# Cached forget logarithms fetched and summed earlier, the second sequence's V pages in the weight ring

## The chip, the cores and the metric

The kernel runs on one core of a Trainium2 chip. The time is device microseconds of one execution of the whole program. Engines are named as in the profile: PE is TensorE (matmuls), PEld its weight loads, DVE VectorE, ACT ScalarE, POOL GpSimd, SP the engine that here only issues DMAs. DMAs are issued by SP and by GpSimd.

## What is computed

A decoder trunk of two layers, for a prompt of 512 tokens and 8 sampled sequences of 4 tokens with the same weights, all in float32. Each layer mixes three branches (a gated recurrence, a forgetting attention called FoX, a gated DeltaNet), merges them by gates, and then runs a layer of 16384 single-neuron experts. The change touches the FoX attention of the sampled sequences, which reads 1024 past positions from paged caches of K, V and forget logarithms:

```python
def _fox_sample(q, k, v, logf, k_past, v_past, logf_past):
    kk = jnp.concatenate([k_past.astype(k.dtype), k], axis=1)
    vv = jnp.concatenate([v_past.astype(v.dtype), v], axis=1)
    lf = jnp.concatenate([logf_past.astype(jnp.float32), logf], axis=1)
    F = jnp.cumsum(lf, axis=1).transpose(0, 2, 1)
    o = _fox_attend(q, F[..., P:], P + jnp.arange(T), kk, vv, F, jnp.arange(P + T))
```

`_fox_attend` is a softmax of the scaled products of q and k plus F(query) - F(key), times v. The pages are of 128 positions, 8 per sequence, found through a page table.

## The kernel before

Each engine runs its own program, a loop over the 2 layers; semaphores (`Sig` objects, one count per step) order them. Inside a layer the work goes: modulation, input projection, first branch (gated recurrence, "hg"), head norms, second branch (DeltaNet, "gdn", with its sequence states, "gseq"), prompt FoX attention ("fox"), sample FoX attention ("seq"), merge, output projection, experts. During the first and second branch TensorE also works off a list of "late" tiles (`LATE`, `late_upto`): projections and gates whose results are needed later. Weights come through a ring of 4 tiles of 512 KB; `ring_full` and `ring_used` count them.

SP's queue in a layer: ring tiles of modulation and projection; a loop over the late tiles that also copies expert rows (`vlaid`, 256 in the whole run), stores gates (`gate_store`), and in its last four turns loads the merge's weights 0 to 3 (`branch_load`, L466 to 468); a wait for `oc_r` (second branch ready); K pages of the 8 sequences, 8 pages of 256 KB each (L496), into two buffers, so that sequence q waits for the scores of q - 2 (`qs_mm`); a wait for all scores and for the stored gates; six gate loads (L507); then the rest of the merge's weights and gates.

GpSimd's queue in a layer: expert tiles for the transposition; the first branch's states; a wait for product 3 * 18 + 2 of the second branch (`g_mm`) and the loads of the second branch's states (L542), their updates and stores; the stores of k, v and logarithms (L614 to 616); the new logarithms and the 64 pages of cached ones into `LG` (L621, L624: 8 new ones and 64 pages of 4 KB, 72 issues); V pages (L639), 8 of 256 KB per sequence, in two places: even sequences in the arena, odd ones in `hflat`, which holds the prompt's forget biases `BF` until the end of the prompt's FoX attention (`ft_cp` 4). V of sequence 0 waits for `fv_cp` 5, V of 1 for `ft_cp` 4, V of q from 2 on for `qo_mm` q - 1 (the product of probabilities and V of sequence q - 2 is done). Then expert tiles again.

VectorE, after the head norm of the second branch (`oc_r`): it spreads the queries of the sequences and the selectors (L1827 to 1845, `qb_r`), waits for the biases `bf_cp`, runs the prompt's maxima, copies and scalings (`fox_max` L1806, `fox_turned` L1825, `fox_scale` L1816), and then waits for the logarithms and sums them along the 1028 positions (`tensor_tensor_scan` at L1864, its drain L1865 signals `lg_r`), and after that takes the maxima of the sequences' scores.

TensorE in the sample attention: `seq_scores(q)` (L1168 products with K pages, then L1173 to L1175 with the summed logarithms; sequence 0 waits for `lg_r` between the two), `seq_probs_t(q)` (L1185, L1186), `seq_values(q)` (L1197, waits for V pages), `seq_out(q)` (L1204), in the order scores 0 and 1, then for each q: probs_t(q), scores(q + 2), out(q - 1), values(q). The merge begins at L1232.

Of the kernel before, what the change touches and what calls it, by code (L numbers as in the profile page):

```python
# [39 lines left out]
NPG = PAST // PAGE  # L40
# [187 lines left out]
def build(nc, a, o):  # L228
# [105 lines left out]
    init_ld, init_v, init_c, init_cl, init_s = (nc.alloc_semaphore(n) for n in ("init_loads", "init_bounds", "init_exp", "init_condition_loaded", "init_silu"))  # L334
# [53 lines left out]
    vc_ld = [Sig("v_pages_loaded0", 16 * 32), Sig("v_pages_loaded1", 16 * 32)]  # L388
# [40 lines left out]

    def v_page(q, pg):  # L430
        if q % 2:
            return hflat[:, pg * 512:(pg + 1) * 512]
        o_ = (28 if pg < 4 else 44) * T + pg % 4 * 512
        return AR[:, o_:o_ + 512]
# [14 lines left out]
    def _(sp):  # L449
        with sp.Fori(0, L) as l:  # L450
# [19 lines left out]
            for t_ in range(NLZ, len(LATE) + 4):  # L470
# [10 lines left out]
                else:  # L481
                    branch_load(t_ - len(LATE))
# [7 lines left out]
            for q in range(NSEQ):  # L490
# [3 lines left out]
                for pg in range(NPG):  # L494
                    r = sp.value_load(PTAB[0:1, q * NPG + pg:q * NPG + pg + 1], min_val=0, max_val=a["ck"].shape[1] - 1)
                    sp.dma_start(k_pages(q)[:, :, pg * PAGE:(pg + 1) * PAGE], a["ck"][l, r]).then_inc(kc_ld[q % 2].sem, 16)  # L496
            sp.wait_ge(qs_mm.sem, qs_mm.at(l, NSEQ))
            sp.nop(nofuse=True)
            for b in range(2):
                sp.wait_ge(gt_st[b].sem, gt_st[b].at(l, 16 * NGT))  # L500
                sp.nop(nofuse=True)

# [31 lines left out]
    def _(g):  # L534
# [46 lines left out]
        with g.Fori(0, L) as l:  # L581
# [19 lines left out]

            g.wait_ge(g_mm.sem, g_mm.at(l, 3 * 18 + 2))
# [15 lines left out]
            g.wait_ge(pt_ld.sem, pt_ld.at(l, 16))  # L618
            g.nop(nofuse=True)
            for q in range(NSEQ):  # L620
                g.dma_start(LG[8 * q:8 * q + 8, PAST:PAST + TS], R_L[0:8, TP + TS * q:TP + TS * (q + 1)]).then_inc(ln_ld.sem, 16)  # L621
                for pg in range(NPG):
                    r = g.value_load(PTAB[0:1, q * NPG + pg:q * NPG + pg + 1], min_val=0, max_val=a["ck"].shape[1] - 1)
                    g.dma_start(LG[8 * q:8 * q + 8, pg * PAGE:(pg + 1) * PAGE], a["cl"][l, r]).then_inc(lg_ld.sem, 16)  # L624

# [4 lines left out]
            for q in range(NSEQ):  # L630
                if q == 1:
                    g.wait_ge(ft_cp.sem, ft_cp.at(l, 4))
                    g.nop(nofuse=True)
                if q >= 2:
                    g.wait_ge(qo_mm.sem, qo_mm.at(l, q - 1))
                    g.nop(nofuse=True)
                for pg in range(NPG):
                    r = g.value_load(PTAB[0:1, q * NPG + pg:q * NPG + pg + 1], min_val=0, max_val=a["ck"].shape[1] - 1)
                    g.dma_start(v_page(q, pg), a["cvv"][l, r]).then_inc(vc_ld[q % 2].sem, 16)  # L639
# [44 lines left out]
    def _(pe):  # L684
# [48 lines left out]
        pe.wait_ge(init_s, 1)  # L733
        with pe.Fori(0, L) as l:
# [453 lines left out]
            def seq_values(q):  # L1188
# [3 lines left out]
                pe.wait_ge(vc_ld[q % 2].sem, vc_ld[q % 2].at(l, 16 * 8 * (q // 2 + 1)))  # L1192
# [1384 lines left out]
```

## Time and profile before

| what | us |
|---|---|
| timed runs | 5227.32, 5242.93, 5246.04; median 5242.93 |
| the profiled execution, its own time | 5229.04 |
| its span, first to last instruction | 5227.5 |
| PE busy | 4843.1 (93%) |
| DVE busy | 2943.3 (56%) |
| POOL busy | 1861.4 (36%) |
| ACT busy | 1068.1 (20%) |
| prompt FoX attention, layer 0 | about 921 to 979 |
| sample FoX attention, layer 0 | about 980 to 1112 |
| the same, layer 1 | about 3589 to 3713 |

Busy time of PE is modelled and includes pipelined matmuls, so the places to look at are its idle stretches. In a timeline row the bracket gives the idle time ahead of it on its engine and what ended it; a letter q behind an engine (DVEq, SPq) means its sequencer. Issuing a DMA on POOL is listed as an instruction of half a microsecond.

### The profile page before, as it was taken

The numbers are of one execution on the slowest core, as the hardware profiler recorded it, in microseconds if no ns is written. First come the engines' busy times: TensorE is split into PE (matmuls) and PEld (weight loads), VectorE is DVE, ScalarE is ACT, GpSimd is POOL, SyncE is SP. The second block draws the span as 40 slices with busy tenths as digits, with TensorE's granted clock in tenths as the row PEclk, the third lists the DMA queues.
The fourth block names the chain that finished last, engine by engine and source line by source line (L and its number), as shares of the span: only waits on it lengthen the run. The fifth ranks groups of instructions, "written<-read, shape, count | busy, mean of one in ns | idle before, by whom it ended". The sixth has DMA issues, their size and how long they took to land.

```text
span 5227.5 us, 84062 instructions
## 1 busy us (share of the span) xinstructions
PE 4843.1 (93%) x25356; PEld 3801.1 (73%) x25356; DVE 2943.3 (56%) x5545; ACT 1068.1 (20%) x2624; POOL 1861.4 (36%) x2605
## 2 busy tenths in 40 slices
PE   8999898798999988999989998987889999889998
PEld 6887776467877765777768877765778777657776
DVE  3643332324889787666436333323348897876664
ACT  1112111210111468000011121111101114680000
POOL 4430000324654445544235200013245544454442
PEclk9999999889999999999999999997999999999999
DMA  8753679476899999999777447895768999999997
GB/s 299 232 176 116 211 245 325 145 254 224 282 314 343 347 368 323 391 415 411 303 264 262 152 124 218 254 299 160 252 211 290 321 344 342 366 321 398 412 404 278
DMA packets 723472, 1489.24 MB, mean 285 GB/s; under 512 B 64593, under 2 KB 405585, under 8 KB 721569
## 3 DMA queue, kind: packets, MB, share of 16 engines
q0 software_dynamic: 249888, 858.18, 44.6%
q1 hardware_dynamic: 473216, 626.61, 35.7%
q8 instruction: 177, 2.90, 0.2%
q14 instruction: 191, 1.56, 0.1%
HBM read 1315.99 MB, written 302.75 MB: 310 GB/s over the span
## 4 chain that ended last, share of the span: by engine, by line
PE 65%; DMA 11%; issue 8%; DVE 7%; SPq 3%; DVEq 2%; POOLq 2%; POOL 1%; ACT 1%; ACTq 0%
PE PS L1357 19%; PE PS L694 10%; PE PS L798 8%; PE PS L1300 8%; DMA xT<-u_rows,arena 4%; PE PS L1232 3%; PE PS L925 2%; PE PS L1251 2%; PE PS L1256 2%; DMA hT<-u_rows,arena 2%; DVE xT L1959 2%; PE PS L837 1%; DMA ring<-in_wst 1%; DMA u_rows<-arena 1%; DMA xT<-v_rows,arena 1%
## 5 line engine op out<-in xcount | busy, mean ns | idle before, releaser
L1300 PE MATMUL PS<-hT,ring 128*128 128x288 f32 x4096 | 1012.8, 407 | 15.8 <-DMA ring<-in_uv 15.8
L1357 PE MATMUL PS<-arena,ring 128*128 128x288 f32 x4096 | 994.5, 406 | 1.4 <-DMA ring<-in_uv 1.4
L1357 PEld LDWEIGHTS PS<-arena,ring 128*128 128x128 f32 x4096 | 777.9, 190 | 217.7 <-DMA ring<-in_uv 2.3
L1300 PEld LDWEIGHTS PS<-hT,ring 128*128 128x128 f32 x4096 | 773.7, 191 | 223.4 <-issue 16.7
L565 POOL DMA_DIRECT2D u_rows<-arena x1024 | 564.9, 553 | 142.2 <-DVE arena L1506 60.1
L798 PE MATMUL PS<-hT,ring 128*128 128x272 f32 x2304 | 597.0, 405 | 6.5 <-DMA ring<-in_wst 6.0
L673 POOL DMA_INDIRECT xT<-u_rows,arena x410 | 416.1, 1015 | 457.2 <-DVE arena L1959 377.8
L1968 DVE SCALAR_TENSOR_TENSOR PS<-xT,arena,PS 128x1024 f32<-128x1024 f32 x344 | 443.3, 1289 | 213.4 <-DMA xT<-v_rows,arena 202.9
L1959 DVE CUSTOM_DVE_ANT_0 xT<-xT,PS 128x1024 f32<-128x1024 f32 x410 | 494.9, 1215 | 105.8 <-DMA xT<-u_rows,arena 104.6
L2177 ACT ACTIVATE arena<-PS 128x272 f32<-128x272 f32 (+12 forms) x540 | 207.8, 395 | 1507.0 <-PE PS L798 524.6
L798 PEld LDWEIGHTS PS<-hT,ring 128*128 128x128 f32 x2304 | 433.6, 195 | 97.0 <-issue 16.9
L673 POOL DMA_INDIRECT xT<-v_rows,arena x390 | 364.8, 935 | 359.1 <-DVE PS L1968 264.7
L694 PE MATMUL PS<-hT,ring 128*128 128x272 f32 x2048 | 478.1, 393 | 0.0
L694 PEld LDWEIGHTS PS<-hT,ring 128*128 128x128 f32 x2048 | 385.4, 190 | 77.6 <-issue 0.9
L1506 DVE STREAM_TRANSPOSE arena<-arena 128x1024 f32<-128x1024 f32 x216 | 265.2, 1236 | 206.3 <-DMA u_rows<-arena 183.3
L561 POOL DMA_DIRECT2D arena<-in_uv x216 | 119.9, 555 | 612.2 <-DVE arena L1506 536.5
L2420 ACT ACTIVATE hT<-hT,RO 128x128 f32<-128x128 f32 x576 | 237.2, 482 | 10.0
L1312 PEld LDWEIGHTS PS<-hT 128*128 128x128 f32 x1152 | 147.3, 194 | 111.9 <-issue 110.0
L1312 PE MATMUL PS<-hT 128*128 128x128 f32 x1152 | 159.2, 282 | 54.5 <-DVE hT L2111 54.2
L542 POOL DMA_DIRECT2D arena<-in_gds x4 | 2.9, 736 | 580.4 <-PE PS L937 580.4
L2177 ACT ACTIVATE hT<-PS 128x512 f32<-128x512 f32 (+2 forms) x32 | 17.1, 542 | 837.8 <-PE PS L1357 707.8
L2416 ACT ACTIVATE hT<-iota,RO 128x128 f32<-128x128 f32 x576 | 182.4, 389 | 9.3 <-PE PS L1312 9.0
(399 smaller groups left out, 5943.5 us busy)
## 6 DMA issues: line engine op xcount, KB each, us to landing
ring<-in_uv SPq DMA_DIRECT2D x512, 512.0 KB, 6.4
ring<-in_wst SPq DMA_DIRECT2D x312, 512.0 KB, 5.7
u_rows<-arena POOLq DMA_DIRECT2D x1024, 128.0 KB, 4.6
v_rows<-in_uv SPq DMA_DIRECT2D x256, 512.0 KB, 6.5
arena<-in_uv POOLq DMA_DIRECT2D x216, 512.0 KB, 6.0
arena<-in_ck SPq DMA_DIRECT2D x128, 256.0 KB, 5.0
arena<-in_cvv POOLq DMA_DIRECT2D x64, 256.0 KB, 3.8
hT<-in_cvv POOLq DMA_DIRECT2D x64, 256.0 KB, 5.4
```

The lines of the kernel that those rows point to most:

```text
L565: g.dma_start(ulaid[i, q], u_out(m)[32 * q:32 * q + 32, :].rearrange("p (e n) -> p e n", e=4)).then_inc(us_st[m % 3].sem, 16)
L673: g.indirect_dma_start(row_buf(n), None, TABLE[table], bass.IndirectOffsetOnAxis(ap=IDX[:, GCOL[blk] + k:GCOL[blk] + k + 1], axis=0)).then ...
L694: i = mm(dst[:, hf, :], w[:, c, :], src[:, c, hf * HT:(hf + 1) * HT], start=(c == 0), stop=(c == DC - 1))
L798: i = mm(PS[:, bank, 0:HT], ring[:, t_ % 4, c, :], hT[:, c, hf * HT:(hf + 1) * HT], start=(c == 0), stop=(c == DC - 1))
L1300: i = mm(PS[:, 2 + s % 2, 0:TD], ring[:, s, c, :], hD[:, c, :], start=(c == 0), stop=(c == DC - 1))
L1312: i = mm(ohp(g)[:, :, j], row_oh(g)[:, j, :], col_oh(g)[:, j, :], start=True, stop=True)
L1357: i = mm(PS[:, 2 + b, 0:TD], ring[:, s, j, :], WB[:, row, :], start=(row == 0), stop=(row == NK - 1))
L1506: NV.transpose(u_out(m).rearrange("p (e c b) -> p e c b", e=4, c=DC), src).then_inc(ut_v.sem, 1)
L1959: i = NV.tensor_tensor_reduce(buf, buf, htk(blk), 1.0, 0.0, ALU.mult, ALU.add, one)
L1968: i = stt(htk(blk), buf, one, htk(blk), ALU.mult, ALU.add)
L2177: copy = lambda out, in_: act(out, in_, ACT.Copy)
L2420: i = act(row_oh(g)[:, j, :], row_oh(g)[:, j, :], ACT.Relu, bias=ROd[:, 2, t_:t_ + 1], scale=NG[:, t_:t_ + 1])
```

## The change

Five edits.

1. GpSimd loads the logarithms (72 issues) after the first branch's states are stored, ahead of the wait on `g_mm`, behind new waits on `rw_g` (the new logarithms are ready, `LG`'s place is free) and the page table.
2. VectorE sums them after spreading the queries, ahead of `qb_r` and of the prompt's first maximum.
3. V pages of sequence 1 go into the weight ring instead of `hflat`, once all four ring slots have been used up to the last late tile; they are issued right behind those of sequence 0. V of sequence 3 (in `hflat`) is issued next, at `ft_cp` 4, ahead of V of sequence 2. The semaphores of odd sequences are split accordingly.
4. SP loads the merge's weights 0 to 3 no longer in the late loop, but after the product of sequence 1 with V (`qo_mm` 2), all scores and the stored gates, ahead of the six gate loads.
5. At the start TensorE waits for the first count of `ad_s` in place of `init_s`, which is gone.

```diff
--- before.py
+++ after.py
@@ -331,7 +331,7 @@
     FPT = [W[7], W[8], W[11], W[12]]
     NTS = [(i * P, P) for i in range(NT)] + [(TP, TSA)]
 
-    init_ld, init_v, init_c, init_cl, init_s = (nc.alloc_semaphore(n) for n in ("init_loads", "init_bounds", "init_exp", "init_condition_loaded", "init_silu"))
+    init_ld, init_v, init_c, init_cl = (nc.alloc_semaphore(n) for n in ("init_loads", "init_bounds", "init_exp", "init_condition_loaded"))
 
     class Sig:
 
@@ -385,7 +385,7 @@
     pt_ld = Sig("page_table_loaded", 16)
     lg_ld, ln_ld, lg_r = Sig("past_logf_loaded", 16 * 64), Sig("new_logf_loaded", 16 * 8), Sig("past_forget_ready", 1)
     kc_ld = [Sig("k_pages_loaded0", 16 * 32), Sig("k_pages_loaded1", 16 * 32)]
-    vc_ld = [Sig("v_pages_loaded0", 16 * 32), Sig("v_pages_loaded1", 16 * 32)]
+    vc_ld = [Sig("v_pages_loaded0", 16 * 32), Sig("v_pages_loaded1", 16 * 24), Sig("v_pages_loaded_ring", 16 * 8)]
     qs_mm, qs_nm, qs_ex = Sig("seq_scores_mm", 8), Sig("seq_max_ready", 8), Sig("seq_probs_ready", 8)
     qp_mm, qp_cp, qo_mm = Sig("seq_probs_t_mm", 8), Sig("seq_probs_t_ready", 8), Sig("seq_pv_mm", 8)
     qb_r = Sig("seq_queries_spread", 1)
@@ -427,7 +427,12 @@
     ID4, SELQ = RO[:, 0, 0:P], RO[:, 0, P:P + 16]
     PVN = [W[5][:, 0:P], W[6][:, 0:P]]
 
+    v_lot = lambda q: (2, 1) if q == 1 else (1, q // 2) if q % 2 else (0, q // 2 + 1)
+    ringf = ring[:, :, :, :].rearrange("p s c j -> p (s c j)")
+
     def v_page(q, pg):
+        if q == 1:
+            return ringf[:, pg * 512:(pg + 1) * 512]
         if q % 2:
             return hflat[:, pg * 512:(pg + 1) * 512]
         o_ = (28 if pg < 4 else 44) * T + pg % 4 * 512
@@ -478,8 +483,6 @@
                     kind, n = LATE[t_]
                     sp.wait_ge(ring_used[t_ % 4], l * G_ALL + B_LT + t_ // 4)
                     sp.dma_start(ring[:, t_ % 4, :, :], a["wst"][l * (G_W * RING) + (gate_tile(n) if kind == "g" else G_ADA * RING + n)]).then_inc(ring_full[t_ % 4], 16)
-                else:
-                    branch_load(t_ - len(LATE))
                 if stored:
                     gate_store(t_ - 4, 1)
 
@@ -494,11 +497,15 @@
                 for pg in range(NPG):
                     r = sp.value_load(PTAB[0:1, q * NPG + pg:q * NPG + pg + 1], min_val=0, max_val=a["ck"].shape[1] - 1)
                     sp.dma_start(k_pages(q)[:, :, pg * PAGE:(pg + 1) * PAGE], a["ck"][l, r]).then_inc(kc_ld[q % 2].sem, 16)
+            sp.wait_ge(qo_mm.sem, qo_mm.at(l, 2))
+            sp.nop(nofuse=True)
             sp.wait_ge(qs_mm.sem, qs_mm.at(l, NSEQ))
             sp.nop(nofuse=True)
             for b in range(2):
                 sp.wait_ge(gt_st[b].sem, gt_st[b].at(l, 16 * NGT))
                 sp.nop(nofuse=True)
+            for n in range(4):
+                branch_load(n)
 
             def gate_load(n):
                 if n >= 6:
@@ -599,6 +606,16 @@
             g.wait_ge(out_st.sem, out_st.at(l, 16 * 2))
             g.nop(nofuse=True)
 
+            g.wait_ge(rw_g.sem, rw_g.at(l, 1))
+            g.nop(nofuse=True)
+            g.wait_ge(pt_ld.sem, pt_ld.at(l, 16))
+            g.nop(nofuse=True)
+            for q in range(NSEQ):
+                g.dma_start(LG[8 * q:8 * q + 8, PAST:PAST + TS], R_L[0:8, TP + TS * q:TP + TS * (q + 1)]).then_inc(ln_ld.sem, 16)
+                for pg in range(NPG):
+                    r = g.value_load(PTAB[0:1, q * NPG + pg:q * NPG + pg + 1], min_val=0, max_val=a["ck"].shape[1] - 1)
+                    g.dma_start(LG[8 * q:8 * q + 8, pg * PAGE:(pg + 1) * PAGE], a["cl"][l, r]).then_inc(lg_ld.sem, 16)
+
             g.wait_ge(g_mm.sem, g_mm.at(l, 3 * 18 + 2))
             g.nop(nofuse=True)
             seq_states_first(l, a["gds"], GST2)
@@ -615,28 +632,24 @@
             g.dma_start(o["fv"][l], VBs).then_inc(out_st.sem, 16)
             g.dma_start(o["fl"][l], R_L[0:8, :]).then_inc(out_st.sem, 16)
 
-            g.wait_ge(pt_ld.sem, pt_ld.at(l, 16))
-            g.nop(nofuse=True)
-            for q in range(NSEQ):
-                g.dma_start(LG[8 * q:8 * q + 8, PAST:PAST + TS], R_L[0:8, TP + TS * q:TP + TS * (q + 1)]).then_inc(ln_ld.sem, 16)
-                for pg in range(NPG):
-                    r = g.value_load(PTAB[0:1, q * NPG + pg:q * NPG + pg + 1], min_val=0, max_val=a["ck"].shape[1] - 1)
-                    g.dma_start(LG[8 * q:8 * q + 8, pg * PAGE:(pg + 1) * PAGE], a["cl"][l, r]).then_inc(lg_ld.sem, 16)
-
             g.wait_ge(out_st.sem, out_st.at(l, 16 * 6))
             g.nop(nofuse=True)
             g.wait_ge(fv_cp.sem, fv_cp.at(l, 5))
             g.nop(nofuse=True)
-            for q in range(NSEQ):
+            for q in (0, 1, 3, 2, 4, 5, 6, 7):
                 if q == 1:
+                    for s in range(RING):
+                        g.wait_ge(ring_used[s], tiles_used(l, B_BR - 1))
+                        g.nop(nofuse=True)
+                if q == 3:
                     g.wait_ge(ft_cp.sem, ft_cp.at(l, 4))
                     g.nop(nofuse=True)
-                if q >= 2:
+                if q >= 2 and q != 3:
                     g.wait_ge(qo_mm.sem, qo_mm.at(l, q - 1))
                     g.nop(nofuse=True)
                 for pg in range(NPG):
                     r = g.value_load(PTAB[0:1, q * NPG + pg:q * NPG + pg + 1], min_val=0, max_val=a["ck"].shape[1] - 1)
-                    g.dma_start(v_page(q, pg), a["cvv"][l, r]).then_inc(vc_ld[q % 2].sem, 16)
+                    g.dma_start(v_page(q, pg), a["cvv"][l, r]).then_inc(vc_ld[v_lot(q)[0]].sem, 16)
 
             g.wait_ge(qt_mm.sem, qt_mm.at(l, 8))
             g.nop(nofuse=True)
@@ -730,7 +743,7 @@
                 i.then_inc(hn_sp.sem, 1)
                 between(n)
 
-        pe.wait_ge(init_s, 1)
+        pe.wait_ge(ad_s.sem, ad_s.first)
         with pe.Fori(0, L) as l:
 
             pe.wait_ge(y_v.sem, y_v.at(l, 0))
@@ -1189,7 +1202,8 @@
                 X = 3 + q % 2
                 pe.wait_ge(qp_cp.sem, qp_cp.at(l, q + 1))
                 pe.nop(nofuse=True)
-                pe.wait_ge(vc_ld[q % 2].sem, vc_ld[q % 2].at(l, 16 * 8 * (q // 2 + 1)))
+                b, n = v_lot(q)
+                pe.wait_ge(vc_ld[b].sem, vc_ld[b].at(l, 16 * 8 * n))
                 pe.nop(nofuse=True)
                 for k in range(9):
                     for c in range(4):
@@ -1842,6 +1856,12 @@
             v.drain()
             for e in range(2):
                 NV.tensor_reduce(pick[:, TSA + e:TSA + e + 1], pick[:, 0:TSA].rearrange("p (c e t) -> p c e t", c=4, e=2)[:, :, e, :], AX.XY, ALU.add)
+            v.wait_ge(lg_ld.sem, lg_ld.at(l, 16 * 64))
+            v.nop(nofuse=True)
+            v.wait_ge(ln_ld.sem, ln_ld.at(l, 16 * 8))
+            v.nop(nofuse=True)
+            NV.tensor_tensor_scan(LG[0:64, 0:PAST + TS], bc(ones[0:64, 0:1], [64, PAST + TS]), LG[0:64, 0:PAST + TS], 0.0, ALU.mult, ALU.add)
+            v.drain().then_inc(lg_r.sem, 1)
             v.drain().then_inc(qb_r.sem, 1)
             v.wait_ge(bf_cp.sem, bf_cp.at(l, HB))
             v.nop(nofuse=True)
@@ -1856,13 +1876,6 @@
                 if t and t % 4 == 0:
                     fox_scale(t // 4 - 1)
             fox_scale(3)
-
-            v.wait_ge(lg_ld.sem, lg_ld.at(l, 16 * 64))
-            v.nop(nofuse=True)
-            v.wait_ge(ln_ld.sem, ln_ld.at(l, 16 * 8))
-            v.nop(nofuse=True)
-            NV.tensor_tensor_scan(LG[0:64, 0:PAST + TS], bc(ones[0:64, 0:1], [64, PAST + TS]), LG[0:64, 0:PAST + TS], 0.0, ALU.mult, ALU.add)
-            v.drain().then_inc(lg_r.sem, 1)
 
             def seq_max(q):
                 B = 5 * (q % 2)
@@ -2178,8 +2191,7 @@
 
         s_.wait_ge(init_cl, 16)
         act(cT[:, :, :], cT[:, :, :], ACT.Silu)
-        s_.drain().then_inc(init_s, 1)
-        for g_ in (z_ev, ad_s, qj_s, gl_s):
+        for g_ in (ad_s, z_ev, qj_s, gl_s):
             s_.drain().then_inc(g_.sem, g_.first)
         s_.wait_ge(init_v, 1)
         act(LB[:, :, :], LB[:, :, :], ACT.Exp)
```

## Rows read from the trace of the kernel before

**Rows 1.** The page: shares of the chain that ended last; GB/s of 40 slices.

```profile
PE 65%; DMA 11%; issue 8%; DVE 7%; SPq 3%; DVEq 2%; POOLq 2%; POOL 1%; ACT 1%; ACTq 0%
GB/s 299 232 176 116 211 245 325 145 254 224 282 314 343 347 368 323 391 415 411 303 264 262 152 124 218 254 299 160 252 211 290 321 344 342 366 321 398 412 404 278
```

**Rows 2.** TensorE in order of time: start us, us, line, tiles, count [idle before <-releaser].

```profile
979.91 3.75 PE L1168 MATMUL PS<-arena 128*32 128x512 f32 x24 [1.08 <-ACT arena L2177]
...
995.86 3.75 PE L1173 MATMUL PS<-arena 128*128 128x512 f32 x4 [12.20 <-DVEq L1865]
...
1017.02 3.75 PE L1168 MATMUL PS<-arena 128*32 128x512 f32 x24 [10.16 <-DMA arena<-in_ck]
...
1044.84 3.75 PE L1168 MATMUL PS<-arena 128*32 128x512 f32 x24 [8.04 <-DMA arena<-in_ck]
...
1105.86 3.64 PE L1197 MATMUL PS<-hT,arena 128*32 128x128 f32 x64 [3.04 <-DMA hT<-in_cvv]
...
1112.17 18.14 PE L1232 MATMUL PS<-arena,ring 128*128 128x272 f32 x78 [0.81 <-ACT arena L2177]
...
3596.47 3.75 PE L1173 MATMUL PS<-arena 128*128 128x512 f32 x4 [4.07 <-DVEq L1865]
```

**Rows 3.** GpSimd in order of time, layer 0: states' load, first and last logarithms.

```profile
718.80 1.46 POOL L542 DMA_DIRECT2D arena<-in_gds  x2 [290.21 <-PE PS L937]
...
906.21 0.52 POOL L621 DMA_DIRECT2D arena<-arena  x1
...
991.60 0.51 POOL L624 DMA_DIRECT2D arena<-in_cl  x1 [0.71 <-issue]
```

**Rows 4.** VectorE in order of time, layer 0.

```profile
461.91 0.17 DVE L1676 TENSOR_TENSOR arena<-arena 16x32 f32<-16x32 f32 x1
...
920.55 0.25 DVE L1844 TENSOR_REDUCE RO<-RO 128x1 f32<-128x16 f32 x2
921.96 0.30 DVE L1806 CUSTOM_DVE_ANT_0 PS<-PS,hT 128x128 f32<-128x128 f32 x1 [1.16 <-PE PS L1107]
...
993.39 2.29 DVE L1864 TENSOR_TENSOR_SCAN arena<-ones,arena 64x1028 f32<-64x1028 f32 x1 [15.80 <-DMA arena<-in_cl]
```

**Rows 5.** Stretch: us, busy (count) of PE, PEld, DVE, ACT, POOL; clock, DMA share, GB/s.

```profile
3574.00:3589.00 15.00, 12.73 (x64) 12.17 (x62) 3.51 (x6) 1.84 (x5) 6.73 (x13) 0.52 0.02 4
```

**Rows 6.** DMA issues between 916 and 938: KB each, median us from issue to landing.

```profile
arena<-in_ck SPq DMA_DIRECT2D x16, 256.0 KB, 3.4
```

**Rows 7.** SP's queue in order of time, layer 0.

```profile
848.75 3.57 SPq L480 DMA_DIRECT2D ring<-in_wst  x1
...
916.25 22.18 SPq L496 DMA_DIRECT2D arena<-in_ck  x16
...
1001.18 74.60 SPq L496 DMA_DIRECT2D arena<-in_ck  x48
1088.61 3.76 SPq L507 DMA_DIRECT2D arena<-gate_tiles  x6
```

**Rows 8.** The chain of waits in order of time: start us, us, what.

```profile
1010.93 5.95 DMA arena<-in_ck
...
1024.34 0.55 SPq L496
...
1034.48 10.22 DMA arena<-in_ck
...
3611.45 6.80 DMA arena<-in_ck
...
3635.75 9.62 DMA arena<-in_ck
```

**Rows 9.** GpSimd and VectorE in the same moment of the fox attention.

```profile
917.94 0.84 POOL L624 DMA_DIRECT2D arena<-in_cl  x1 [0.71 <-issue]
917.99 0.69 DVE L1832 COPY arena<-arena 128x1024 f32<-128x1024 f32 x1
```

**Rows 10.** TensorE's first product.

```profile
6.72 0.39 PE L745 MATMUL PS<-ring,cT 128*9 128x128 f32 x2 [6.72 <-DMA ring<-in_wst]
```

## Prediction

> **What bounds the kernel now.** I read the page first: on the chain that ended last TensorE has 65% and DMA 11% [rows 1]. A change that moves loads can only win where TensorE waits for one, so the next view was TensorE's order of time in the sample attention (`seq_scores` and its neighbours), in the same window of layer 1 too. Three waits stand there in each of the two layers. First, after `fox_out_t(3)` the scores of sequence 0 start, do their 24 key products, and then stand still for 12.20 us in layer 0 and 4.07 us in layer 1, released by VectorE's drain at L1865, the scan of the forget logarithms [rows 2]. Second, the scores of later sequences wait for K pages, in layer 0 10.16 us for sequence 2 and 8.04 for sequence 4 [rows 2]. Third, 3.04 us for the V pages of sequence 7 just ahead of the merge [rows 2].
>
> Why the scan is late: GpSimd begins the 72 small loads of forget logarithms at 906.21, after the second branch's states, and issues the last page at 991.60; VectorE's scan then runs from 993.39 for 2.29 us [rows 3, 4]. 85.9 us for 72 issues is 1.19 us each, so this is an issue-bound queue, and nothing in the fox attention hides its end. In layer 1 the queue is the same, but the fox attention there ended later against it, in a stretch with a granted clock of 0.52, half speed, the 1.2 GHz level [rows 5]; so the same late scan costs 4.07 us instead of 12.20.
>
> **The change, part by part.**
>
> *Logarithms fetched earlier.* The 72 issues move behind `rw_g`, which VectorE signals at about 462.1 (last operation 461.91 + 0.17), and ahead of the wait at L542, on which GpSimd sat idle for 290.21 us until 718.80 [rows 3, 4]. 462.1 + 85.9 = 548, so 170 us are left before GpSimd's next step, the states' load. Nothing queued behind the new wait is late. Cost 0; without that cover it would be up to 85.9 us.
>
> *Scan moved.* Taken away: 12.20 + 4.07 = 16.3 us of TensorE's wait. Put in ahead of `qb_r` and `fox_max(0)`: VectorE ends its preparation at 920.8 and the first maximum starts at 921.96, when TensorE's scores are there [rows 4]. A scan of 2.29 us and two drains end near 923.4, so the first maximum, the exponential behind it and everything in the fox pipeline come 1.5 us later. Bounds per layer: 0 if the pipeline makes it up, 2.5 if it all adds. I take 1.5, since each engine of that pipeline waits for the other: -3.0 us for two layers. Saved by this part: 13.3 us.
>
> *V pages.* In the old order V pages 0 and 1 are issued when the logarithms are done, from about 993, on top of the K pages of sequence 2; V pages 2 and 3 go back to back on top of the K pages of 4 and 5. In the new one V 0 and V 1 (the latter into the ring, all four slots of which are free once the late tiles are done) go out beside the fox attention, V 3 right at `ft_cp(4)`, near 980, and V 2 alone beside K 4. So K 2 meets only the tail of V 3, and K 4 meets V 2 but no longer V 3. What a K page costs: in the fox attention, with only the logarithms beside it, 3.4 us to landing (16 pages) [rows 6]; the last page of K 2 with V 1 beside it 5.95 us; the last page of K 4 with V 2 and V 3 beside it 10.22 us, in layer 1 6.80 and 9.62 [rows 8]. New K 4 is in the position of old K 2 (one V sequence beside it): it lands 4.27 us earlier in layer 0 and 2.82 in layer 1. New K 2 could land 2.5 us earlier, but SP's queue itself is then the limit: 16 pages take 22.18 us [rows 7], and K 4's first page goes out 23.16 us after K 2's first (1001.18 to 1024.34) [rows 7, 8], so only 1.0 us per layer is there. The bound of the whole effect: 48 pages took SP 74.60 us where 3 x 22.18 = 66.5 would do [rows 7], so at most 8.1 us per layer; the other end is 0. I take 5.3 + 3.8 = 9.1 us. The Trainium skill (Trainium Kernel Development and Optimization, Key Constraints) says that DMAs of the SP and GpSimd queues all run on the same 16 DMA engines and interleave. By that rule the rows of K pages with and without V pages beside them belong to one resource, and the trace agrees (3.4 against 5.95 and 10.22 us).
>
> V 3 ahead of V 2 costs nothing: V 2's wait (`qo_mm` 1) is the same as before, and its pages are needed only after the scores of sequence 4.
>
> *Branch weights 0 to 3.* They leave the end of SP's late loop, where they were hidden, and come after the scores of sequence 7, ahead of the six gate loads. Before, the six gate loads took SP 3.76 us from 1088.61, and the merge starts at 1112.17 [rows 2, 7]. A 512 KB issue costs SP up to 3.57 us when the DMA engines are full [rows 7]. Four of those and the gates: 14.3 + 3.8 = 18.1 us, to 1106.7 and a landing behind it; the first tile and gate are there before 1112 and the rest come in the order in which the merge uses them. So the merge itself doesn't wait. But 2 MB now travel beside V 7, on which TensorE already waits. The page's slices show at most some 400 GB/s [rows 1], so the whole of it would be 5.2 us; V 7's own issue from GpSimd is slower than the engines, so I take 1.0 us per layer, bounds 0 and 5.2: -2.0 us. V 7 is what is late next, and K 6 and K 7 stay as they are.
>
> *Vector and GpSimd together.* 144 issues now run beside the second branch's preparation. Where they met in the fox attention, one GpSimd issue took 0.84 us instead of 0.51 while VectorE's copy of 128x1024 kept its 0.69 us [rows 9]: GpSimd gave way, and it has 170 us of room. Cost 0; the other bound is the third rival. The Trainium skill (SBUF — State Buffer, section SBUF: two separate sides) says that VectorE and GpSimd share one pair of ports by an exclusive lock, and that the one which starts first holds it for the whole instruction. By that rule VectorE could be the one that waits; the only meeting in the rows shows it the other way round.
>
> *Start.* TensorE waits for one drain of ScalarE less. Its first product starts at 6.72, released by the DMA of the ring's tile [rows 10], so this is 0, at most 0.2.
>
> **The sum.** 16.3 - 3.0 + 9.1 - 2.0 = 20.4 us less. The profiled execution took 5229.04 us (span 5227.5 and 1.5 around it), so its like would take 5208.6. But the timed runs are 5227.32, 5242.93 and 5246.04, and the profiled one is near their lower end. Against the median of 5242.93 the sum gives 5222.5; against the mean of the four times, 5236.3, it gives 5215.9. I take the last, 5216. In ratio this is 0.996, and a measurement of this kernel can tell about 0.5% (26 us) from no change.
>
> **The rivals.**
>
> 1. *The wait is removed, the traffic is not.* K 4 lands as late as before because V 2 alone fills the engines (for it: K and V together exceed what is moved; against: K 2 beside V 1 took 5.95), and the branch loads cost V 7 their full 5.2 us. Then 16.3 - 3.0 - 10.4 = 2.9 us less: 5233. Chance 0.13.
>
> 2. *More than the sum.* SP never waits, 8.1 us per layer in place of 5.3 and 3.8 (+7.1 us), or the end of layer 1's fox attention runs at full clock, as in layer 0: before, a faster end only made the scan wait longer, so 12.20 - 4.07 = 8.1 us are to be had there that the sum leaves out. 20.4 + 7 to 20.4 + 10 is 27 to 30 us less: about 5207. For it: the half-speed stretch [rows 5] stands in one layer only. Against: V 2 still runs beside K 4. Chance 0.22.
>
> 3. *Slower: the ports.* If each moved issue holds VectorE up by the 0.33 us that GpSimd lost in [rows 9], then in the second branch's chain, where TensorE, VectorE and ScalarE wait for each other, 144 x 0.33 = 47.5 us come on top: 5216 + 47.5 = 5263. It decides from 20.4 / 144 = 0.14 us per issue. Against: late tiles fill TensorE's waits there, and no VectorE duration in the fox attention grew under the same issues. Chance 0.06.
>
> 4. *The change does not do what it says:* the scan waits for `rw_g`'s loads after all. With 170 us of room this has no place in the trace; a chance below 0.01, kept with the third.
>
> The forecast itself, 14 to 26 us less, has 0.59. **Chances:** faster by over 0.5%: rival 2 and the edge of the forecast, 0.28. Slower by over 0.5%: 0.05. Within 0.5%: 0.67. **Range:** low end, 5227 less 29: 5198. High end, rival 1 with a run like the slower ones, 5243 less 3: 5240.
>
> **What the profile of the changed kernel would show.** Right: GpSimd's 72 loads end near 550, no idle time ahead of the products at L1173 in sequence 0 and 16 us less wait in all; VectorE's scan near 921 and the fox pipeline 1.5 us later; K 4's last page landing in 6 to 7 us; SP's 48 K pages in about 69 us; the wait for V 7 about 1 us longer than 3.04; gate loads landed before the merge. Wrong: K 4 landing still in 10 us (then rival 1), a merge that starts with a wait for the ring or the gates, a VectorE duration in the second branch above that of before (rival 3), or a fox attention longer by much more than 1.5 us because K and V pages move beside it.

## The result and the profile after

The changed kernel took 5229.4 us, the median of 14 runs (5212.13 to 5247.45), against 5242.68 for the kernel before (14 runs, 5227.32 to 5249.76): a ratio of 0.9977, 95% interval 0.9967 to 0.9987. That is 12 us less by the ratio and 13 by the medians. The forecast was 20.4 us less, 5216: the direction and the range hold, and the change is within 0.5%, but the saving is about three fifths of what the sum gave. Its profiled execution has a span of 5226.0 us, 1.5 less than before, and that alone misleads: slow stretches of TensorE's clock fall in different places from run to run. The comparison has to be made stage by stage.

The page of the changed kernel, the row of TensorE's granted clock in 40 slices and the chain's shares (for [rows 1]):

```profile
PEclk8999999889999999999999999998899999999999
PE 62%; DMA 12%; DVE 9%; issue 7%; SPq 4%; DVEq 4%; ACT 1%; POOL 1%; POOLq 0%; ACTq 0%
```

TensorE in order of time, the kernel before, layer 0, from the first product of `fox_scores` to the first of `fox_out_t`, and a stretch at the same place (its granted clock is the third number from the right):

```profile
920.61 0.49 PE L1105 MATMUL PS<-arena 64*128 64x128 f32 x4
...
923.23 0.65 PE L1116 MATMUL PS<-ident,arena 128*128 128x128 f32 x2 [0.42 <-ACT arena L2333]
...
934.90 0.61 PE L1135 MATMUL PS<-ident,arena 128*128 128x128 f32 x4
```

```profile
930.00:945.00 15.00, 13.61 (x102) 10.06 (x100) 9.52 (x32) 6.13 (x21) 6.42 (x13) 1.00 0.46 130
```

TensorE in order of time, changed kernel, layer 0 from the start of the prompt's FoX attention to the V pages of sequence 7, and two rows of layer 1 (for [rows 2]):

```profile
927.46 0.49 PE L1118 MATMUL PS<-arena 64*128 64x128 f32 x4
...
931.77 0.80 PE L1129 MATMUL PS<-ident,arena 128*128 128x128 f32 x2 [2.12 <-ACT arena L2345]
932.50 0.80 PE L1118 MATMUL PS<-arena 64*128 64x128 f32 x4
933.23 1.22 PE L1120 MATMUL PS<-arena,ident 128*128 128x128 f32 x4
...
949.27 0.61 PE L1148 MATMUL PS<-ident,arena 128*128 128x128 f32 x4
...
998.66 2.91 PE L1181 MATMUL PS<-arena 128*32 128x512 f32 x24 [1.08 <-ACT arena L2190]
1001.51 2.70 PE L1186 MATMUL PS<-arena 128*128 128x512 f32 x4
...
1018.48 3.75 PE L1181 MATMUL PS<-arena 128*32 128x512 f32 x24 [7.75 <-DMA arena<-in_ck]
...
1045.67 3.75 PE L1181 MATMUL PS<-arena 128*32 128x512 f32 x24 [4.70 <-DMA arena<-in_ck]
...
1109.38 3.31 PE L1211 MATMUL PS<-hT,arena 128*32 128x128 f32 x64 [4.54 <-DMA hT<-in_cvv]
...
3533.72 0.65 PE L1129 MATMUL PS<-ident,arena 128*128 128x128 f32 x2 [2.13 <-ACT arena L2345]
...
3706.06 3.64 PE L1211 MATMUL PS<-hT,arena 128*32 128x128 f32 x64 [3.92 <-DMA hT<-in_cvv]
```

Three things are to be seen. The wait for the scan is gone: the products at L1186 start at 1001.51 without a bracket, right behind the key products. The waits for K pages of sequences 2 and 4 are 7.75 and 4.70 us instead of 10.16 and 8.04. And a new one stands at the other end: TensorE now idles 2.12 us instead of 0.42 ahead of the first transposed probabilities at L1129 (2.13 in layer 1), and behind that gap a product of 64x128 takes 0.80 us for four and one of 128x128 1.22 us, where the same rows ahead of the gap take 0.49 and 0.71.

The stretches of the same profile, us, busy time and count of PE, PEld, DVE, ACT and POOL, then granted clock, DMA share and GB/s:

```profile
927.00:932.00 5.00, 2.88 (x19) 1.83 (x17) 3.99 (x13) 3.00 (x7) 1.80 (x4) 0.93 0.96 324
932.00:945.00 13.00, 13.00 (x56) 9.86 (x55) 5.21 (x24) 3.46 (x17) 4.11 (x8) 0.50 1.09 353
945.00:951.00 6.00, 4.87 (x38) 3.67 (x36) 3.82 (x14) 2.10 (x8) 0.00 (x0) 1.00 0.80 208
```

From 932 to 945 the granted clock is 0.50, the 1.2 GHz level of the two. VectorE and GpSimd, the changed kernel (for [rows 3, 4]):

```profile
927.38 0.24 DVE L1858 TENSOR_REDUCE RO<-RO 128x1 f32<-128x16 f32 x2
928.02 2.29 DVE L1863 TENSOR_TENSOR_SCAN arena<-ones,arena 64x1028 f32<-64x1028 f32 x1 [0.39 <-issue]
930.78 0.30 DVE L1820 CUSTOM_DVE_ANT_0 PS<-PS,hT 128x128 f32<-128x128 f32 x1 [0.47 <-issue]
```

```profile
465.03 0.53 POOL L614 DMA_DIRECT2D arena<-arena  x1 [34.26 <-DVEq L1691]
...
550.64 0.51 POOL L617 DMA_DIRECT2D arena<-in_cl  x1 [0.70 <-issue]
723.86 1.50 POOL L549 DMA_DIRECT2D arena<-in_gds  x2 [172.72 <-PE PS L950]
```

The loads run from 465.03 to 551.15, and GpSimd then waits 172.72 us more for its next step, as forecast. The scan starts at 928.02 and the first maximum at 930.78.

### The profile page after: what moved, and what is told of

Its sections match the earlier page's. It is cut to its first block, busy times and chain, and to the rows that moved or that the text cites. A ratio compares the mean times of both kernels' runs of the same rounds, so it can differ in the third digit from the quotient of the medians.

```text
span 5226.0 us, 84081 instructions
## 1 busy us (share of the span) xinstructions
PE 4874.7 (93%) x25356; PEld 3822.6 (73%) x25356; DVE 2944.7 (56%) x5545; ACT 1067.9 (20%) x2624; POOL 1862.2 (36%) x2605
## 4 chain that ended last, share of the span: by engine, by line
PE 62%; DMA 12%; DVE 9%; issue 7%; SPq 4%; DVEq 4%; ACT 1%; POOL 1%; POOLq 0%; ACTq 0%
PE PS L1371 19%; PE PS L707 10%; PE PS L811 7%; DMA xT<-u_rows,arena 5%; PE PS L1246 3%; PE PS L938 3%; DVE xT L1972 2%; PE PS L1314 2%; PE PS L1265 2%; PE PS L1270 2%; DMA hT<-u_rows,arena 2%; DMA u_rows<-arena 1%; DMA ring<-in_wst 1%; PE PS L850 1%; SPq L499 1%
## 5 line engine op out<-in xcount | busy, mean ns | idle before, releaser
L2432 ACT ACTIVATE hT<-hT,RO 128x128 f32<-128x128 f32 x576 | 237.3, 482 | 10.6 <-issue 0.7
L1246 PE MATMUL PS<-arena,ring 128*128 128x272 f32 x768 | 179.9, 398 | 1.6 <-ACT arena L2190 1.6
```

The lines of the kernel that those rows point to most:

```text
L1246: i = mm(PS[:, 2 * (m % 4) + hf, 0:HT], ring[:, ys % 4, (4 if st == 1 else 0) + c, :], src[:, c, hf * HT:(hf + 1) * HT], start=(c == 0), s ...
L2432: i = act(row_oh(g)[:, j, :], row_oh(g)[:, j, :], ACT.Relu, bias=ROd[:, 2, t_:t_ + 1], scale=NG[:, t_:t_ + 1])
```

## Experiments

Three stretches of each profile are compared in the experiments. *Opening*: from the first product of `fox_scores` to the first of `fox_out_t`. *FoX*: from the same product to the first key product of sequence 0. *Sample*: from there to the merge's first product. A pair gives layers 0 and 1; every length of a stretch is a difference of start times in TensorE's order of time (opening of the changed kernel in layer 0: 949.27 - 927.46 = 21.8). *Gap* is TensorE's idle time ahead of the first transposed probabilities. Each row has one profile of two layers; the ratio comes from 5 to 14 timed runs.

| kernel | ratio to before (interval) | gap | opening | FoX | sample |
|---|---|---|---|---|---|
| before | 1 | 0.42, 0.42 | 14.3, 14.3 | 59.3, 66.1 | 132.3, 124.0 |
| e7, before again | 0.9993 (0.9980 to 1.0006) | 0.42, 0.42 | 14.3, 14.3 | 64.5, 66.1 | 124.0, 120.5 |
| changed | 0.9977 (0.9967 to 0.9987) | 2.12, 2.13 | 21.8, 20.7 | 71.2, 66.8 | 116.5, 116.0 |
| e8, changed again | 0.9984 (0.9969 to 0.9999) | 2.11, 2.12 | 17.6, 20.2 | 67.6, 68.0 | 114.8, 116.2 |
| e1, scan back | 0.9973 (0.9958 to 0.9988) | 0.42, 0.42 | 14.3, 14.3 | 59.3, 59.3 | 117.6, 116.1 |
| e2, loads only | 0.9961 (0.9947 to 0.9976) | 0.42, 0.42 | 14.3, 14.3 | 64.6, 64.5 | 116.0, 112.8 |
| e10, loads only again | 0.9956 (0.9942 to 0.9969) | 0.42, 0.42 | 14.3, 14.3 | 59.1, 64.6 | 113.9, 114.7 |
| e3, loads and scan | 0.9987 (0.9974 to 0.9999) | 2.12, 2.13 | 19.1, 20.7 | 66.9, 78.7 | 112.7, 111.4 |
| e4, filled gap | 0.9977 (0.9961 to 0.9993) | filled | 16.0, 16.0 | 67.7, 67.8 | 114.3, 114.8 |
| e5, branch weights late | 0.9962 (0.9949 to 0.9975) | 0.42, 0.42 | 14.3, 14.3 | 66.0, 59.3 | 117.9, 116.4 |
| e6, filled K waits | 0.9958 (0.9945 to 0.9971) | 0.42, 0.42 | 14.3, 14.3 | 64.5, 59.3 | 113.4, 111.2 |
| e9, all filled | 0.9954 (0.9935 to 0.9972) | 0.42, 0.42 | 14.3, 14.3 | 58.9, 58.9 | 111.7, 111.6 |

**e1: the scan back at the end of the FoX attention.**

```diff
-            v.wait_ge(lg_ld.sem, lg_ld.at(l, 16 * 64))
...
-            v.drain().then_inc(lg_r.sem, 1)
             v.drain().then_inc(qb_r.sem, 1)
...
             fox_scale(3)
+
+            v.wait_ge(lg_ld.sem, lg_ld.at(l, 16 * 64))
...
+            v.drain().then_inc(lg_r.sem, 1)
```

> The changed kernel with one part undone: the scan of the forget logarithms stands behind fox_scale(3) again; loads, V pages and branch weights stay changed. What is to be explained: in the changed kernel TensorE stands idle 2.12 us instead of 0.42 ahead of the first transposed probabilities of the fox attention, in both layers, and runs at half speed for 10 to 12 us right behind it; from the first product of fox_scores to the first fox_out_t it takes 21.8 and 20.7 us, before 14.3 and 14.3. Theory idle (the gap that the scan opens lets the clock fall): gap 0.4, full clock behind it, 14.3 us in both layers; the scan now hides behind the 24 key products of sequence 0, whose wait is under 0.5 us; the time is 12 to 15 us below the changed kernel, ratio to before 0.995. Theory traffic (V 0, V 1 and the K pages moving beside the start of the fox attention lower the clock): the traffic is still there, so half speed stays, about 20 us to fox_out_t, and only the 1.7 us per layer of the gap come back. Theory chance: slow stretches fall anywhere, 14 to 21 us without a pattern.

TensorE at the same place in e1, and the stretch that follows:

```profile
929.79 0.71 PE L1120 MATMUL PS<-arena,ident 128*128 128x128 f32 x4
930.92 0.65 PE L1129 MATMUL PS<-ident,arena 128*128 128x128 f32 x2 [0.42 <-ACT arena L2346]
931.50 0.49 PE L1118 MATMUL PS<-arena 64*128 64x128 f32 x4
931.93 0.71 PE L1120 MATMUL PS<-arena,ident 128*128 128x128 f32 x4
...
987.61 3.75 PE L1181 MATMUL PS<-arena 128*32 128x512 f32 x24 [1.09 <-ACT arena L2191]
991.29 2.23 PE L1186 MATMUL PS<-arena 128*128 128x512 f32 x4
```

```profile
932.00:945.00 13.00, 11.62 (x88) 8.91 (x89) 8.00 (x36) 5.30 (x23) 4.31 (x8) 1.00 1.09 354
```

With the same traffic (a DMA share of 1.09 in both kernels from 932 to 945) the granted clock is 1.00 instead of 0.50. The opening is 14.3 us in both layers. So the theory of the traffic falls for this stretch: what differs is the scan ahead of it, with its gap and its delay. e4 tells these two apart. The scan hides where it used to stand, now that its data is there: the products at 991.29 follow the key products without a wait. What did not show is the size in the timed runs: 0.9973 with its interval overlaps that of the changed kernel, where 12 to 15 us were expected; the profile's FoX and sample stretches together are 14 to 18 us shorter (352.3 us over two layers against 370.5 and 366.6), so the profile and the median don't agree in size.

**e2: only the loads early.** The kernel before; the 72 loads stand behind a wait on `rw_g` ahead of the wait on `g_mm`, and nothing else changes.

```diff
+            g.wait_ge(rw_g.sem, rw_g.at(l, 1))
+            g.nop(nofuse=True)
+            g.wait_ge(pt_ld.sem, pt_ld.at(l, 16))
...
+                    g.dma_start(LG[8 * q:8 * q + 8, pg * PAGE:(pg + 1) * PAGE], a["cl"][l, r]).then_inc(lg_ld.sem, 16)
+
             g.wait_ge(g_mm.sem, g_mm.at(l, 3 * 18 + 2))
...
```

> The kernel before with one part alone: the 72 loads of the forget logarithms go out behind rw_g, the scan keeps its place behind fox_scale(3), V pages and branch weights are as before. By the forecast's sum this is the scan's wait without its price: the waits of 12.20 and 4.07 us are gone, about 16 us less, 0.997; V 0 goes out beside the fox attention here too, V 1 at ft_cp 4. Against e1_scan_back it lacks the V pages' part, forecast as 9 less 2 us. Theory idle and theory traffic: as in e1_scan_back (traffic here is K pages and V 0 only).

This one part gives 0.9961, and the same kernel again (e10) 0.9956: 20 and 23 us less than before, where about 16 us and 0.997 were expected. The whole change gives 12 and, in e8, 8 us. The intervals of the two kernels still touch or overlap, but both ratios with the loads only lie below both of the changed kernel's.

**e3: loads and scan.** e2, and the scan ahead of `qb_r` as in the change.

> The kernel before with loads and scan moved as in the change, V pages and branch weights as before. Against e2_loads_only only the scan's place differs. Theory idle: a gap of 2.1 us, half speed behind it, 20 to 22 us to the first fox_out_t in both layers, and 12 to 15 us more than e2_loads_only: ratio to before 0.999 to 1.000. The forecast's own price: 3 us more than e2_loads_only and full clock. Theory traffic: only V 1 is missing beside the start of the fox attention, so little differs from the changed kernel.

The gap of 2.12 us and the slow opening are back, without V 1 beside them, and the median is 5228.0 against 5218.8 of e2 on the same chip: 9 us more for moving one instruction of 2.29 us; by the ratios, 0.9987 and 0.9961, it is 14 us, and their intervals just overlap. Expected were 12 to 15. Its layer 1 has a FoX attention of 78.7 us, with three more stretches at half speed in it.

**e4: the gap filled.** The changed kernel.

```diff
             fox_scores(1)
+            for _ in range(10):
+                mm(PS[:, 5, 0:P], ident[:, :], ident[:, :], start=True, stop=True)
```

> The changed kernel with ten products of the identity with itself put behind fox_scores(1), into a bank of PSUM that nobody uses then: they fill the 2.1 us in which TensorE waits for the first maxima, and change no result. The scan still delays the maxima by 1.7 us. Theory idle: the clock stays full behind it, about 16 us to the first fox_out_t in both layers, 8 to 11 us below the changed kernel, 0.9955 to 0.996 of before. Theory traffic or a plain delay: half speed stays at 20 to 22 us and the time is that of the changed kernel, 0.9977.

TensorE in order of time, e4, where the fill at L1154 takes the place of the wait (a product of the code is listed as two, so ten are 20), and its stretch:

```profile
927.07 0.71 PE L1120 MATMUL PS<-arena,ident 128*128 128x128 f32 x4
927.62 2.40 PE L1154 MATMUL PS<-ident 128*128 128x128 f32 x20
929.90 0.65 PE L1129 MATMUL PS<-ident,arena 128*128 128x128 f32 x2
930.48 0.49 PE L1118 MATMUL PS<-arena 64*128 64x128 f32 x4
930.90 0.71 PE L1120 MATMUL PS<-arena,ident 128*128 128x128 f32 x4
```

```profile
925.00:943.00 18.00, 17.14 (x130) 13.22 (x128) 12.69 (x52) 8.37 (x29) 5.98 (x12) 1.00 1.05 337
```

The scan still delays the maxima, but TensorE isn't idle: the clock stays at 1.00 and the opening is 16.0 us in both layers, that is 14.3 plus the 1.7 us of delay (2.12 - 0.42). So in the opening the delay costs 1.7 us per layer, and the clock behind the idle gap the rest. The time, however, is that of the changed kernel, 0.9977, not the 0.9955 to 0.996 expected. The FoX attention as a whole still takes 67.7 and 67.8 us, against 71.2, 66.8, 67.6 and 68.0 in the changed kernel: here half speed begins in both layers behind the idle places of 1.45 and 1.55 us later in the attention, which the fill leaves open. Whether the filled gap has to do with that is not shown, because the same places do it without any moved scan. Of the 14 layers with a gap of 0.42 us and nothing filled in this attention, half speed begins behind 1.34 us of idle time in none, behind 1.45 us in 3, behind 1.55 us in 8. The two layers of e10, first without and then with it:

```profile
973.59 1.30 PE L1118 MATMUL PS<-ident,arena 128*128 128x128 f32 x8 [1.55 <-ACT arena L2335]
...
977.34 3.68 PE L1129 MATMUL PS<-arena 128*128 128x64 f32 x32
...
3561.45 1.30 PE L1118 MATMUL PS<-ident,arena 128*128 128x128 f32 x8 [1.55 <-ACT arena L2335]
...
3567.21 6.93 PE L1129 MATMUL PS<-arena 128*128 128x64 f32 x32
```

That is why the FoX attention takes 59.3 or some 65 us in one and the same kernel: past the opening it takes 44.8 to 45.0 us in 6 of these layers and 50.2 to 51.8 in 8, and 51.7 in both of e4.

**e5: branch weights late.** e2, with `branch_load(0)` to `(3)` behind all scores, as in the change.

```diff
-                else:
-                    branch_load(t_ - len(LATE))
...
+            for n in range(4):
+                branch_load(n)
```

> e2_loads_only (early loads, scan at its old place, V pages as before) with one more part of the change: the merge's weights 0 to 3 leave the late loop and are loaded after all scores, ahead of the six gate loads. From the first key product of sequence 0 to the merge e2 took 116.0 and 112.8 us and e3, which shares its loads, 112.7 and 111.4; the changed kernel and e1 took 116.0 to 117.6. Theory branch (the 2 MB beside V 7 are what the V part gives back): 115 to 118 us here, the wait for V 7 at 4 to 8 us. Theory pages (the order of the V pages gives it back): 111 to 115 us as in e2 and e3, V 7's wait 1 to 5. The time differs from e2 by 0 to 8 us.

The sample stretch is 117.9 and 116.4 us against 111.4 to 116.0 in the six layers of e2, e10 and e3. TensorE's wait ahead of V 7 in layer 0 of e5 and of e2:

```profile
1110.29 3.64 PE L1199 MATMUL PS<-hT,arena 128*32 128x128 f32 x64 [6.74 <-DMA hT<-in_cvv]
```

```profile
1099.05 3.64 PE L1199 MATMUL PS<-hT,arena 128*32 128x128 f32 x64 [1.57 <-DMA hT<-in_cvv]
```

And the last V page's landing in the chain of waits, the changed kernel in layers 0 and 1, then the kernel before in its second profile (e7):

```profile
1102.93 6.32 DMA hT<-in_cvv
...
3700.25 5.68 DMA hT<-in_cvv
```

```profile
1100.00 3.17 DMA hT<-in_cvv
```

The ten layers with the 2 MB beside V 7 (changed, e8, e1, e4, e5) have this landing at 5.5 to 6.3 us, mean 5.9; the ten without (before, e7, e2, e10, e3) at 2.9 to 3.4, mean 3.2. So V 7 lands 2.7 us later per layer. The sample stretch says 3.6 us per layer (113.6 on average in the six layers without, 117.2 in e5), but from one profile, and its waits for K 7 (7.75 and 6.42 us), which end before these loads go out, are long too. The timed ratio, 0.9962 beside e2's 0.9961, doesn't resolve 7 us.

**e6: the waits for K pages filled.** e2, with 30 products of the identity ahead of the scores of sequence 2 and 20 ahead of those of sequence 4.

```diff
+                for _ in range({0: 30, 2: 20}.get(q, 0)):
+                    mm(PS[:, 5 * (q % 2), 0:P], ident[:, :], ident[:, :], start=True, stop=True)
                 if q + 2 < NSEQ:
                     seq_scores(q + 2)
```

> e2_loads_only with products of the identity put ahead of the waits for K pages: 30 ahead of the scores of sequence 2, 20 ahead of those of sequence 4, into the bank that these scores overwrite; no result changes. There TensorE stands idle 8.1 and 6.4 to 7.0 us and the 24 key products behind it take 3.75 us, against 1.95 at full clock. Theory idle: the products behind the filled waits take about 2 us each time, 2 to 3 us less per filled wait, some 8 us in all over two layers. Theory that idle time matters only in the fox attention, or a filler that is too long: no gain, or a loss of up to 4 us.

The sample stretch is 113.4 and 111.2 us, 2.0 us per layer below the mean of e2 and e10 (114.4): half of the 8 us expected over two layers. The timed runs don't separate it from e2.

**e7 and e8: the two kernels once more.**

> The kernel before, unchanged, for a second profile: gap of 0.42 us and 14.3 us to the first fox_out_t in both layers, the scan's wait from 4 to 12 us, and the other stretches as before but for slow stretches in other places. Theory chance would have half speed at the start of the fox attention in one of four such looks; theory idle in none.

> The changed kernel, unchanged, for a second profile: theory idle has half speed behind the 2.12 us gap in both layers again, 19 to 22 us to the first fox_out_t; the time is again 0.9977 of before. Theory chance: 16 us where no slow stretch falls there.

In every layer the opening goes with the gap. In the six with a gap of 2.12 us it took 17.6 to 21.8 us, mean 20.0, with 3.5 to 12 us of it at half speed; in the sixteen with 0.42 us it took 14.3 each time. Layer 0 of e8, at 17.6 us, lies below the 19 to 22 expected, and e8's ratio is 0.9984 instead of 0.9977. e7 shows something else that matters for the forecast. K 4 in the unchanged kernel, chain of waits and TensorE:

```profile
1035.37 6.69 DMA arena<-in_ck
```

```profile
1042.19 3.75 PE L1168 MATMUL PS<-arena 128*32 128x512 f32 x24 [4.42 <-DMA arena<-in_ck]
```

The landing of 10.22 us on which a term rested is 6.69 us in the same kernel's next profile, and the scan's waits are 7.02 and 3.62 us instead of 12.20 and 4.07.

**e9 and e10: idle time filled all along, and e2 again.** e9 is e6 with six products ahead of query blocks 2 and 3 of the FoX attention, six behind `fox_out(31)` and five behind `fox_out_t(3)`.

```diff
...
+                if t > 4 and t % 4 == 1:
+                    pe.wait_ge(fp_cp.sem, fp_cp.at(l, 2 * t + 1))
+                    pe.nop(nofuse=True)
+                    fox_fill(6, 2)
             fox_out(30)
             fox_out(31)
+            fox_fill(6, 2)
             fox_out_t(3)
+            fox_fill(5, 2)
```

> e6_filler_seq with more products of the identity where TensorE stands idle in the fox attention: six ahead of the transposed probabilities at the start of query blocks 2 and 3 (idle 1.4 us each), six behind fox_out(31) and five behind fox_out_t(3) (idle 1.3 and 1.1 us), into bank 2, which is free by then; no result changes. In the kernels with the scan at its old place a stretch at half speed stands at the end of the fox attention, and the whole takes 59.3 or about 64.5 us from its first product to the first key product. Theory idle: the stretch at half speed is shorter or gone, 58 to 60 us in both layers, and the first key products take 2 us. If idle time had nothing to do with it: 59 to 65 us as before, plus up to 1 us of filler. The time lies 0 to 8 us below e6's 0.9958.

> e2_loads_only unchanged, beside e9 on the same chip: 14.3 us to the first fox_out_t, gap 0.42 us in both layers, 112 to 116 us from the first key product to the merge; 0.996 of before.

The end of the FoX attention in e9 (fills at L1142), TensorE in order of time:

```profile
978.04 3.68 PE L1129 MATMUL PS<-arena 128*128 128x64 f32 x32
981.56 1.56 PE L1142 MATMUL PS<-ident 128*128 128x128 f32 x12
983.01 0.63 PE L1137 MATMUL PS<-ident,arena 128*128 128x128 f32 x4
983.48 1.28 PE L1142 MATMUL PS<-ident 128*128 128x128 f32 x10
984.73 1.99 PE L1180 MATMUL PS<-arena 128*32 128x512 f32 x24
986.64 1.98 PE L1185 MATMUL PS<-arena 128*128 128x512 f32 x4
```

The 32 products at 978.04 take 3.68 us and the key products 1.99 (in [rows 2] 3.75). With these places filled the granted clock stays at 1.00 through the FoX attention in both layers, which take 58.9 us, the shortest of all, and 111.7 and 111.6 us for the sample stretch. The profile is that of the fastest of its six runs (5191.31 us). The median is 5212.7 us, 0.9954 of before, against 5214.3 and 0.9956 for e10 on the same chip. Both are faster than before and have medians below that of the changed kernel in its own 14 runs; between the two the runs don't decide. The simpler one, e2, is the version to take.

## Why the prediction was right or wrong

**Logarithms fetched earlier** (cost 0): right. The first loads went out at 465.03, the last at 550.64 (forecast 548), with 172.72 us left.

**The scan's wait removed** (16.3 us): right in kind; 16.3 and, in the second profile of the kernel before, 10.6 us were there, mean 13.5, and nothing is left of it.

**The price of the moved scan** (3.0 us, bounds 0 to 2.5 per layer): this is the step that failed. I priced it as a delay of 1.5 us per layer. The delay was 1.7. But it stands on TensorE as an idle gap, and in every layer with that gap open TensorE ran at half speed for a stretch behind it. The opening became 5.7 us longer per layer (20.0 against 14.3), so 11.4 us in place of 3.0, and outside the bounds. For the opening, e1 and e4 show that it is the gap and neither the traffic nor the delay. What it makes in the whole is less sharp: the rest of the FoX attention gave 2.7 us back over two layers, e3 is 9 us above e2 by the medians and 14 by the ratios, and e1 and the changed kernel don't separate in the timed runs. The profile had the sign of it: in [rows 2] the 24 key products behind each wait take 3.75 us, where e9 has them at 1.99, and [rows 5] has a half-speed stretch in the same attention. I took the clock for something that happens to the kernel, not for something that an edit can call up.

**V pages** (9.1 us): mis-sized, and put down to the wrong edit. Without the scan's wait the sample stretch took 118.5 us on average in the four layers of the kernel before, and 113.6 in e2, e10 and e3: early loads alone save 4.9 us per layer. The place is another too. The forecast gave the wait for K 2 only 1.0 us per layer and K 4 the rest. Measured, the wait for K 2 is 10.2 to 10.8 us in the four layers before and 7.7 to 8.1 in all sixteen with early loads and no fill ahead of K 2, most likely because V 0 now goes out beside the FoX attention (in e2 from 919.03 on) and only one V sequence beside K 2. The order of the V pages and the ring add nothing that shows: e1, which has them, takes 116.8, and e5, which hasn't, 117.2. The forecast leaned on K 4's landing of 10.22 us, which the same kernel doesn't repeat; in the changed kernel K 4 lands in 6.8 to 7.8 us (four layers, 6 to 7 forecast), and in e7, which has the old order, in 6.69.

**Branch weights** (2.0 us, bounds 0 to 5.2 per layer): mis-sized within its bounds. V 7 lands 2.7 us later per layer, 5.4 in place of 2.0; by e5's stretch it is 7.2. The merge itself didn't wait for weights or gates, as forecast. The four loads took SP 2.59 us in layer 0, not the 14.3 of the working. The rule of the Trainium skill (Trainium Kernel Development and Optimization, Key Constraints) that the DMAs of all queues share 16 engines agrees with this: the 2 MB came from SP's queue and V 7 from GpSimd's, and V 7 landed in 5.9 us instead of 3.2.

**Vector and GpSimd together** (cost 0; rival 3): right, the rival is out. From `rw_g`'s last operation to the first operation of the second branch's chain it takes 73.4 us in every layer, with and without the loads, most of which fall in just that stretch (537.5 - 464.1 in the changed kernel). To the load of the second branch's states it takes 256.9 us in the four layers before and 255.2 to 259.8 in the twenty with the loads. The exclusive lock of the ports that the Trainium skill describes (SBUF — State Buffer, section SBUF: two separate sides) cost VectorE nothing that these stretches show.

**Start** (0): right. The first product starts at 6.71 us, behind the same DMA.

**The sum by measured terms,** two layers, means of two profiles each: -13.5 for the scan's waits, +11.4 for the openings, -2.7 for the rest of the FoX attention (49.7 to 48.4 us per layer, slow stretches behind 1.45 and 1.55 us among it, which come and go), -5.2 for the sample stretch (118.5 to 115.9). That is -10.0, and the whole from the first FoX product to the merge gives 378.4 - 368.5 = 9.9. The timed runs say 12, and 8 in e8. The forecast's terms for the same three places were 16.3, -3.0 and 7.1 (9.1 less 2.0); measured were 13.5, -8.7 (-11.4 and 2.7) and 5.2. So of the 10.4 us between 20.4 and 10.0 the moved scan made 5.7, its removed wait 2.8 and the sample stretch 1.9. That the last came out near its forecast is luck: its gain stands at K 2 and comes from the early loads, where the forecast had it at K 4 and from the V pages. The profiled executions as wholes don't show the saving (spans of 5226.0 and 5230.3 us against 5227.5 and 5220.7): both of the kernel before lie some 14 us under their medians, and outside this stretch they are 10 to 18 us shorter than the changed kernel's. Why stays open; the timed runs leave no room for a loss of that size. Rival 1 had the right place for part of it (the branch weights at V 7's cost), but by its own working it would be 2.9 us less; rival 2 didn't come.

The 5216 was also measured from 5236.3, the mean of four times. The 14 runs have a median of 5242.7, which is 6 of the 13 us by which it missed.

## What to carry to other kernels

An instruction that is moved to an engine's slack ahead of a pipeline's first step can have two prices: its delay, and what TensorE's clock does behind the gap that it opens. Read the durations of the same matmul ahead of and behind the gaps that are already in the trace before pricing a new one. A wait that ends in data is best met by fetching the data early and leaving the computation where it hides: e2 moves only the loads, and its two medians save about twice what the whole change does. And a term that rests on one row of one profile should have a second profile of the same kernel behind it, or a range as wide as what such a row can vary (10.22 and 6.69 us here).

## What the runs showed that was not expected

TensorE's clock fell behind a gap of 2.12 us in six of six layers and stayed full behind 0.42 us in sixteen of sixteen. Between the two it is a matter of the single execution: behind idle places of 1.45 and 1.55 us in the same attention it fell in 3 and in 8 of 14 layers, with a DMA share of no more than 0.01 behind e10's gap at 3561.45. With these places filled (e9) the FoX attention ran at full clock in both layers and took 58.9 us. With only the gap at the start filled (e4) the clock fell at the later places in both layers, and nothing was gained in the median. Whether that is more than their usual turn, two layers don't tell.
